# A transformer layer with a product-key expert mixer: moving the splits of the first key pass, the top-k work and the order of picks and row fetches

### Which function is being tuned?

```python
def peer_ffn(h, w_q, sub_keys, u_tab, v_tab):
    q = (ht @ w_q).reshape(T, PEER_HEADS, 2, PEER_HALF)          # 8 heads, 2 x 128 sub-keys
    s = jnp.einsum('thpd,hpnd->thpn', q, sub_keys)
    vals, idx = lax.top_k(s, K)                                  # K = 16, per half
    cand = vals[:, :, 0, :, None] + vals[:, :, 1, None, :]
    top_s, top_pos = lax.top_k(cand.reshape(T, PEER_HEADS, K * K), K)
    ...
    experts = (i1 * PEER_NKEYS + i2).reshape(T, PEER_HEADS * K)  # 128 of 16384 experts per token
    gates = jax.nn.softmax(top_s, axis=-1)
    a = gelu(einsum('td,ted->te', xb, u_tab[eb]), approximate=False)
    y = einsum('te,ted->td', gb * a, v_tab[eb])
```

### What was edited?

The lo parts of u in the first sweep (steps 2 to 127) are computed by GpSimd instead of the vector engine; the two engines count them on two semaphores, and `wait_lo` picks the right one. A pair of heads' top-k takes 6 steps instead of 9, so a token tile takes 27 steps instead of 40, and the five tiles end at step 142 instead of 207. Rows go at an even 12/5 a step in the second sweep (before: 2 a step, and 3 from step 200 on) and 9/5 in the third (before: 7/4). Picks keep 16 ahead of rows, one for each row (before: three for two rows until the first 384 are done, and the last 128 three for two rows from row 316 on). Buffers of gates and choices are four deep, and the loads at the start of the third sweep wait for less before they are issued.

```diff
@@ -57,6 +57,6 @@
 HEADS_LAST = len(HEADS_STAGES)
-STEP_STAGES = ((0, 1), (2,), (3,), (4, 5), (6, 7), (8, 9), (10,), (11,), (12,))
+STEP_STAGES = ((0, 1), (2, 3), (4, 5, 6), (7, 8, 9), (10, 11), (12,))
 PAIR_STEPS = len(STEP_STAGES)
 SOFTMAX_AT = PAIRS_OF_HEADS * PAIR_STEPS
-TOPK_FROM, TOPK_PERIOD = 7, 40
+TOPK_FROM, TOPK_PERIOD = 7, 27
 
@@ -73,4 +73,3 @@
 DENSE_ORDER = (2, 3, 0, 1)
-ROWS_FROM, ROWS_FAST = 134, 200
-PICKS, LATE_PICKS = 4, 316
+ROWS_FROM, PICKS = 134, 4
 
@@ -1110,3 +1109,3 @@
     topk_stage(g, dve, stage, scores, g.tops_a[:, x % 2, heads, :],
-               g.chosen_a[:, x % 2, heads].rearrange("p h k l -> p (h k l)"), g.pairs_read, g.pairs_done)
+               g.chosen_a[:, x % DENSE, heads].rearrange("p h k l -> p (h k l)"), g.pairs_read, g.pairs_done)
 
@@ -1190,4 +1189,4 @@
     late = 2 * N - 1
-    rows = 2 * (min(m, late) - ROWS_FROM + 1) + max(0, min(m, late) - ROWS_FAST + 1)
-    return min(GATHERED * CHOSEN, rows + max(0, m - late) * 7 // 4)
+    rows = 12 * (min(m, late) - ROWS_FROM + 1) // 5
+    return min(GATHERED * CHOSEN, rows + max(0, m - late) * 9 // 5)
 
@@ -1196,6 +1195,3 @@
 
-    if e < 0:
-        return 0
-    early, late = min(EARLY * CHOSEN, 2 * TURN + e * 3 // 2), max(0, e - LATE_PICKS) * 3 // 2
-    return min(GATHERED * CHOSEN, early + late)
+    return min(GATHERED * CHOSEN, 2 * TURN + e + 1) if e >= 0 else 0
 
@@ -1237,5 +1233,5 @@
     g.coef = g.at("coef", 194.25, [P, 2, TURN])
-    g.gates_a = g.at("gates_a", 194.5, [P, 2, HEADS, TOPK])
-    g.chosen_a = g.at("chosen_a", 120, [P, 2, HEADS, TOPK, 2])
-    g.tops_a = g.at("tops_a", 122, [P, 2, HEADS, TOPK])
+    g.gates_a = g.at("gates_a", 38, [P, DENSE, HEADS, TOPK])
+    g.chosen_a = g.at("chosen_a", 120, [P, DENSE, HEADS, TOPK, 2])
+    g.tops_a = g.at("tops_a", 52.5, [P, 2, HEADS, TOPK])
     g.s_work = [g.at(f"s_work{s}", 124 + 2 * s, [P, 2, 2, NKEYS]) for s in range(2)]
@@ -1259,3 +1255,4 @@
     g.raw_in = [sem(f"raw_in{s}") for s in range(RAWS)]
-    g.hi_ready, g.lo_ready, g.tile_done, g.gelu_done = (sem(n) for n in ("hi_ready", "lo_ready", "tile_done", "gelu_done"))
+    g.hi_ready, g.lo_ready, g.lo_ready_dve, g.tile_done, g.gelu_done = (sem(n) for n in (
+        "hi_ready", "lo_ready", "lo_ready_dve", "tile_done", "gelu_done"))
     g.act_stored = [sem(f"act_stored{s}") for s in range(GELUS)]
@@ -1307,6 +1304,17 @@
 
-def split_expert_lo(g, dve, m):
+def split_expert_lo(g, eng, m):
+
+    eng.wait_ge(g.hi_ready, m + 1)
+    done = g.lo_ready if 2 <= m < N else g.lo_ready_dve
+    split_lo(eng, g.lo[m % SPLITS][:], g.raw[m % RAWS][:], g.hi[m % SPLITS][:]).then_inc(done, 1)
 
-    dve.wait_ge(g.hi_ready, m + 1)
-    split_lo(dve, g.lo[m % SPLITS][:], g.raw[m % RAWS][:], g.hi[m % SPLITS][:]).then_inc(g.lo_ready, 1)
+
+def wait_lo(g, eng, m):
+
+    if m < 2:
+        eng.wait_ge(g.lo_ready_dve, m + 1)
+    elif m < N:
+        eng.wait_ge(g.lo_ready, m - 1)
+    else:
+        eng.wait_ge(g.lo_ready_dve, m - N + 3)
 
@@ -1315,3 +1323,3 @@
 
-    pe.wait_ge(g.lo_ready, m + 1)
+    wait_lo(g, pe, m)
     if m >= 2:
@@ -1452,3 +1460,3 @@
     for m in range(2 * N):
-        sp.wait_ge(g.lo_ready, m + 1)
+        wait_lo(g, sp, m)
         load_raw(g, sp, m + RAWS)
@@ -1479,6 +1487,2 @@
             sp.dma_start(g.act_late[m - N], g.gelu[m % GELUS][:]).then_inc(g.act_stored[m % GELUS], 16)
-    for s in range(GELUS):
-        sp.wait_ge(g.act_stored[s], 16 * ((2 * N - 1 - s) // GELUS + 1))
-    sp.wait_ge(g.pairs_done, TOPK_TILES * PAIRS_OF_HEADS)
-    load_gates(g, sp, 1)
     for n in range(N):
@@ -1490,5 +1494,11 @@
             sp.wait_ge(g.cf_ready, n + 1)
+            if n < GELUS:
+                last = 2 * N - GELUS + n
+                sp.wait_ge(g.act_stored[last % GELUS], 16 * (last // GELUS + 1))
             load_dense_act(g, sp, n + ACTS)
-        if n % GROUP == 0 and 1 < n // GROUP + 1 < N // GROUP:
-            sp.wait_ge(g.cf_ready, n)
+        if n % GROUP == 0 and n // GROUP + 1 < N // GROUP:
+            if n == 0:
+                sp.wait_ge(g.tile_done, 2 * N)
+            else:
+                sp.wait_ge(g.cf_ready, n)
             load_gates(g, sp, n // GROUP + 1)
@@ -1570,3 +1580,3 @@
         if x is not None and at == SOFTMAX_AT + 1:
-            exponents(g.gates_a[:, x % 2], x + 1)
+            exponents(g.gates_a[:, x % DENSE], x + 1)
         for s in range(GATHERED):
@@ -1618,3 +1628,3 @@
         pair, step = divmod(at, PAIR_STEPS)
-        gates = g.gates_a[:, x % 2]
+        gates = g.gates_a[:, x % DENSE]
         if pair < PAIRS_OF_HEADS:
@@ -1634,3 +1644,3 @@
                 dve.tensor_copy(g.picked_gates[:, EARLY, :].rearrange("p (h k) -> p h k", k=TOPK), gates)
-                chosen_rows(g, dve, EARLY, g.chosen_a[:, x % 2]).then_inc(g.chosen_ready, 1)
+                chosen_rows(g, dve, EARLY, g.chosen_a[:, x % DENSE]).then_inc(g.chosen_ready, 1)
 
@@ -1700,3 +1710,3 @@
             coefficients(m + 2 - 2 * N)
-        if m + 2 < 3 * N:
+        if N <= m + 2 < 3 * N:
             split_expert_lo(g, dve, m + 2)
@@ -1712,2 +1722,4 @@
             compare(gate_batch(m + 2))
+        if m == N:
+            dve.wait_ge(g.tile_done, N)
         topk_steps(m)
@@ -1761,2 +1773,4 @@
 
+    for m in range(2, N):
+        split_expert_lo(g, pool, m)
     pool.wait_ge(g.chosen_ready, 1)
@@ -1780,4 +1794,4 @@
             pe.wait_ge(g.s_out, QTILES)
-        chosen = g.chosen_a[:, x % 2].rearrange("p h k l -> p (h k) l")
-        for n, src in enumerate((chosen[:, :, 0], chosen[:, :, 1], g.gates_a[:, x % 2].rearrange("p h k -> p (h k)"))):
+        chosen = g.chosen_a[:, x % DENSE].rearrange("p h k l -> p (h k) l")
+        for n, src in enumerate((chosen[:, :, 0], chosen[:, :, 1], g.gates_a[:, x % DENSE].rearrange("p h k -> p (h k)"))):
             last = pe.transpose(g.sps_all[:, 0, n, :], src, g.ident)
```

### Where does the old version spend its time?

How to read it: one execution, slowest core, us unless ns; L and a number is a source line. 1 busy time by engine, 2 the same in 40 slices (tenths; PEclk the granted TensorE clock), 3 DMA queues, 4 the chain that set the end, 5 groups by cost and what they waited for, 6 DMA issues and landing times.

```text
span 3142.9 us, 42846 instructions
## 1 busy us (share of the span) xinstructions
PE 2855.5 (91%) x15980; PEld 2599.8 (83%) x15980; DVE 2183.0 (69%) x3710; ACT 1232.3 (39%) x2286; POOL 1287.8 (41%) x1033
## 2 busy tenths in 40 slices
PE   3995689999999999999999988787898988899998
PEld 2883477889999999999999987777897777688887
DVE  6344653778668778587878776556677766788886
ACT  3123255223347767643544443323432222232222
POOL 0000010000000000388777877777745888754440
PEclk8996699999999999999999998898999999999999
DMA  6420022214556566588888887777899888999994
GB/s 244 180 78 8 28 101 112 66 59 146 182 176 209 201 199 207 187 267 276 281 289 273 276 274 233 255 243 233 305 408 340 302 302 283 321 370 360 371 362 177
DMA packets 326282, 721.54 MB, mean 230 GB/s; under 512 B 41920, under 2 KB 157760, under 8 KB 324288
## 3 DMA queue, kind: packets, MB, share of 16 engines
q1 hardware_dynamic: 235968, 450.12, 41.2%
q0 software_dynamic: 90112, 268.76, 25.4%
HBM read 604.45 MB, written 114.29 MB: 229 GB/s over the span
## 4 chain that ended last, share of the span: by engine, by line
PE 34%; POOL 30%; issue 9%; DMA 4%; DVE 4%; ACT 1%; SPq 1%; DVEq 0%; ACTq 0%
POOL picked_act L1751 18%; PE mix L1332 15%; POOL rows L1758 12%; PE sps_all L1810 7%; PE mix L1810 6%; PE mix L109 5%; DMA rows<-in_v,eidx 2%; SPq L1297 1%; DVE lo L99 1%; PE sps_all L1792 1%; ACT onehot L1526 1%; PE sps_all L1417 1%; DMA raw<-in_u 1%; DVE ys L1664 1%; DMA gate_d<-free_lo 1%
## 5 line engine op out<-in xcount | busy, mean ns | idle before, releaser
L1332 PE MATMUL mix<-a_hi,hi 128*128 128x320 f32 (+1 forms) x3072 | 827.1, 324 | 82.8 <-DVE lo L99 81.8
L1751 POOL DMA_INDIRECT picked_act<-act_early,aidx x384 | 463.3, 1207 | 997.6 <-DMA act_late<-gelu 880.9
L1664 DVE SCALAR_TENSOR_TENSOR ys<-rows,coef,ys 128x1024 f32<-128x1024 f32 x504 | 637.2, 1284 | 329.9 <-DMA rows<-in_v,eidx 287.2
L1332 PE MATMUL mix<-a_lo,hi 128*128 128x320 f32 (+1 forms) x3072 | 821.9, 322 | 0.0
L1332 PE MATMUL mix<-a_hi,lo 128*128 128x320 f32 (+1 forms) x3072 | 820.3, 322 | 0.0
L1758 POOL DMA_INDIRECT rows<-in_v,eidx x512 | 646.2, 1262 | 354.1 <-DVE ys L1664 223.3
L99 DVE TENSOR_TENSOR lo<-raw,hi 128x1024 fp32r<-128x1024 f32 x384 | 469.3, 1222 | 259.7 <-ACT hi L94 259.6
L1332 PEld LDWEIGHTS mix<-a_hi,hi 128*128 128x128 f32 x3072 | 545.5, 192 | 91.7 <-DVE lo L99 90.5
L94 ACT ACTIVATE hi<-raw 128x1024 fp32r<-128x1024 f32 x384 | 404.6, 1054 | 447.6 <-PE mix L1810 400.5
L1332 PEld LDWEIGHTS mix<-a_lo,hi 128*128 128x128 f32 x3072 | 547.2, 192 | 0.0
L1332 PEld LDWEIGHTS mix<-a_hi,lo 128*128 128x128 f32 x3072 | 546.5, 192 | 0.0
(11 more groups left out here) (265 smaller groups left out, 3950.9 us busy)
## 6 DMA issues: line engine op xcount, KB each, us to landing
raw<-in_u SPq DMA_DIRECT2D x256, 512.0 KB, 4.7
raw<-in_v SPq DMA_DIRECT2D x128, 512.0 KB, 5.8
act_late<-gelu SPq DMA_DIRECT2D x128, 320.0 KB, 5.0
act_in<-act_late SPq DMA_DIRECT2D x128, 256.0 KB, 6.8
act_early<-gelu SPq DMA_DIRECT2D x128, 192.0 KB, 1.8
gate_d<-free_lo SPq DMA_DIRECT2D x19, 1024.0 KB, 6.8
gt<-gate_d SPq DMA_DIRECT2D x64, 256.0 KB, 7.1
free_lo<-gate_d SPq DMA_DIRECT2D x64, 256.0 KB, 7.1
```

Source lines behind the costliest of these rows:

```text
L1332: done = pe.matmul(dst, w, a[:, k, cols], start=first, stop=last)
L1664: dve.scalar_tensor_tensor(sums, row, coef, sums, ALU.mult, ALU.add).then_inc(g.rows_done, 1)
L1751: pool.indirect_dma_start(out=g.picked_act[:, e:e + 1], out_offset=None, in_=act_tables[e // (EARLY * CHOSEN)], in_offset=bass.IndirectOff ...
```

### How fast was the old version?

| | before |
|---|---|
| median of the runs | 3142.22 us |
| the profiled execution's own time | 3144.68 us |
| its span in the profile | 3142.9 us |
| PE (matmul) busy | 2855.5 us, 91% |
| DVE busy | 2183.0 us, 69% |
| ACT busy | 1232.3 us, 39% |
| POOL busy | 1287.8 us, 41% |
| granted TensorE clock, mean | 0.954 |

### Faster or slower?

Change in run time: -3.9%.

The changed kernel takes 3015.27 us (median of 8 runs, 3009.89 to 3023.55) against 3139.39 us for the kernel before in the same runs: a ratio of 0.9608, 95% interval 0.9593 to 0.9622, so 124 us less. The profiled execution has a span of 3011.8 us. PE is busy 2809.2 us (93%), DVE 2174.8 us (72%), ACT 1235.1 us (41%), POOL 1617.8 us (54%); the mean granted TensorE clock is 0.972.

The account below looks back on a forecast made before the run. It took the first sweep as bound by TensorE, the second's slow stretch by GpSimd's picks and rows, and the third as near its DMA limit: 3142 - 80 - 10 + 17 = 3069 us, range 3030 to 3115 us.

Parts of the forecast that it names:

- the slow steps: Second sweep: 40 steps at 10 us, held by GpSimd's picks and rows, would cost about 7.6 us each, 96 us less.
- The second sweep, forecast -80 us: Second sweep: 96 us less from its slow 40 steps, some 15 us given back for higher DMA load, so -80.
- 15 us were given back: Second sweep: higher DMA load from 2.4 rows a step, share already 0.83 at two, costs some 15 us.
- The third sweep, forecast +7 us in all: Third sweep: -10 us for loads issued earlier at its start, +17 us for added rows and picks.
- earlier loads: Start of the third sweep: loads issued earlier there give -10 us.
- more rows and picks: Third sweep: 8 more rows cost 12 us, some 75 picks done earlier before another 5 or so: +17 us.
- DMA is near its limit: Third sweep: DMA share 0.89 taken as near the limit, so 8 more 512 KB rows cost about 1.5 us each.
- The first sweep, forecast 0: First sweep: bound by TensorE, so taking 1.22 us a step of lo off the vector engine shortens nothing: 0 us.
- it should stay hidden: First sweep: GpSimd's 3.15 us subtraction fits under a roughly 4.5 us step with two steps of lead, costing 0.
- The strongest way to the other side: First sweep: GpSimd's subtractions and denser top-k hinder each other, lo over 5.3 us, 100 us more, about 3170; slower overall 0.09.

### Why the prediction came out wrong

The direction was right and the size was not: 3069 us with a range of 3030 to 3115 us was forecast, 3015 us was measured, 124 us less than before instead of 73. Three steps failed: the gain of the slow steps in the second sweep was sized too small and taken for the only one there, a DMA limit was put on the third sweep that did not hold it, and the loss in the first sweep was put at nothing.

**The main cause.** The change is faster because rows and picks now come at an even pace that GpSimd can keep. In the second sweep GpSimd needs 1.43 to 1.55 us for each indirect operation (a pick or a row). Before, from step 200 to about step 237, it was asked for 3 rows and 4.5 picks a step, 7.5 operations, while a step of TensorE's work lasts 7.3 us. It did 279 operations in 400 us, 1.43 us each, and so these steps took 10.53 us each. The vector engine waited for rows, the lo part of the next tile stood behind them in its program, and TensorE waited for that; TensorE's mean granted clock in these 400 us was 0.90. With 4.8 operations a step the same steps took 7.34 us each, at full clock, 121.0 us less for the 38 of them. With the new pace alone put into the kernel before, the second sweep fell from 1069.9 to 931.2 us and the kernel took 2986.19 us (0.952 of before). With the old pace alone put back into the change it took 3146.97 us (1.004 of before). The pace is the order of rows and of picks together; one without the other was not tried.

**The second sweep, forecast -80 us, measured -138.7 us.** The mechanism was right: GpSimd's operations over a step's time, in the steps with three rows. The term was mis-sized in three places, and its 59 us alone carry the time out of the range.
- For the slow steps 96 us were forecast, 40 steps from 10 to 7.6 us each; 38 steps from 10.53 to 7.34 us each gave 121.0 us. The 10 us were read from 1900 to 2300 us, but the slow steps ran from 1831 to 2231 us, so that clear steps were averaged in. The 7.6 us were read from 1500 to 1700 us, where TensorE stood a little, too (busy 196.12 of 200 us).
- Nothing was counted outside the slow steps. The 72 steps ahead of them gave 7.8 us and the 17 behind them 9.9 us. Ahead of them 5 operations a step were asked for. This alone did not hold TensorE up: with the old pace kept and only the rest changed, the same 72 steps took 528.7 us, as with the whole change; with the new pace alone and the top-k left among them they did, too. So both together, the top-k and 5 operations a step, cost these 7.8 us. With the old pace kept and the rest changed the whole second sweep took 1046.7 us instead of 1069.9.
- 15 us were given back for a DMA load that would rise from 0.83. No run shows such a cost: the share rose to 0.92, and TensorE was busy 200.00 of 200 us, at full clock.

**The third sweep, forecast +7 us in all (-10 for earlier loads, +17 for more rows and picks), measured -20.2 us.** The step that failed is "DMA is near its limit", from which 17 us more were forecast for 8 more rows and 75 more picks. Before, the slow middle of this sweep was held by GpSimd's pace again. Windows of the third sweep, kernel before (the stretch and its length; busy us and number of instructions of PE, PEld, DVE, ACT and POOL; granted clock, DMA share, GB/s):

```profile
2464.60:2564.60 100.00, 89.75 (x371) 72.32 (x370) 69.55 (x78) 24.66 (x30) 80.80 (x64) 0.95 0.87 294
...
2764.60:2864.60 100.00, 100.00 (x443) 82.77 (x442) 83.54 (x92) 28.44 (x36) 46.99 (x34) 1.00 1.00 369
```

Changed kernel:

```profile
2353.70:2453.70 100.00, 96.57 (x422) 78.39 (x420) 79.09 (x87) 28.69 (x35) 81.41 (x62) 1.00 0.97 347
2453.70:2553.70 100.00, 92.42 (x393) 74.99 (x393) 78.03 (x85) 27.73 (x34) 82.01 (x60) 0.97 0.94 330
```

Before, with picks at three for two rows, GpSimd made 64 operations in 100 us at a DMA share of 0.87, and TensorE did 371 matmuls; once the picks were over it did 443 at a share of 1.00. So a share of 0.89 was no limit. With one pick a row the demand is 3.6 operations a step instead of 4.4, and TensorE does 392 to 422 in the five windows from 2353.7 to 2853.7 us. With the old pace put back alone the third sweep took 776.9 us against 758.1 us, and with the new pace put alone into the kernel before it took 762.4 us against 778.3 us. So the pace accounts for 16 to 19 of the 20 us. The earlier loads, forecast at 10 us, gave nothing that shows: with the old order put back alone the third sweep took 757.9 us and the kernel 3018.99 us (0.962 of before, 0.9593 to 0.9651, against the change's 0.961). They do remove one wait of 9.1 us; that a later, bound part of the sweep takes it back is likely and was not shown. Whether the part that is left is held by GpSimd (60 to 62 operations in 100 us) or by DMA (share 0.94 to 0.98) was not tried. From 2453 to 2853 us GpSimd waited 0.3 us for the vector engine, and one of its operations lasted about 1.35 us in the mean, where it was 1.2 us in the second sweep.

**The first sweep, forecast 0, measured +34.6 us.** The step that failed was "it should stay hidden". It was argued from the length of GpSimd's subtraction, 3.15 us in a step of 4.5 us, and that part was right: it took 2.5 us, and TensorE waited for it 0.4 us in the whole sweep. What was left out is what it does to the vector engine. The strongest way to the other side named that the two engines hinder each other, but only as a slower lo and 100 us. In fact lo stayed fast and the vector engine's own instructions waited: from 750 to 1300 us its compares had a mean of 2.04 us instead of 1.22. Over five lines of the top-k and gate work these delays come to about 113 us (50 x 0.82 for the compares, 17 x 0.72 for a match of 128x1088, 18 x 1.20, 17 x 1.23 and 17 x 1.04 for two tiny copies and a tensor-scalar). They come on top of top-k work that is half as dense again, so the one-hot matrices, which TensorE needs for the gates, came late: TensorE stood 23.6 us in 10 waits, and its granted clock was 0.96 from 900 to 1250 us where it had been 1.00. Three runs separate the two ingredients (the kernel before has 556.3 us). GpSimd's lo with the old top-k: first sweep 553.4 us. The dense top-k with lo on the vector engine: 567.3 us. The dense top-k with GpSimd's subtractions cut to an eighth of their columns: 550.3 us. Both together: 590.9 us.

**In sum**, -7 + 34.6 - 138.7 - 20.2 = -131 us by the profiled executions. The errors of the second (59 us) and third sweep (27 us) outweighed that of the first (35 us), and 3015 us fell below the range. That the forecast was not further off is luck: the first sweep's loss, which it had at nothing, cancelled part of the other two errors. GpSimd's lo parts, which the change begins with, are a loss of 24 us beside its dense top-k (590.9 against 567.3 us for the first sweep). The new pace with lo and top-k left as before took 2986 us, and the change with the sparse top-k of before, GpSimd's lo parts kept, 2977 us. The ratios are 0.952 and 0.950, and their intervals overlap, but the four runs of each, taken side by side, do not (2982.07 to 2990.49 and 2976.24 to 2981.55 us). So the rest of the change may be worth some us where the vector engine has room; which part of it was not tried.

### What carries over to other kernels?

Count an engine's demand per step (operations times its measured time per operation, gaps included) against the step's time in every stretch with its own rate; where a stream is issued in order, a burst over the capacity makes the step as long as its operations take (here 7.4 operations of 1.43 us, 10.5 us), and an even rate just below it cost nothing here (4.8 a step, TensorE busy 200.00 of 200 us). Before work is moved from the vector engine to GpSimd, ask not only whether it fits there but which vector instructions run beside it. Here compares and matches with two SBUF inputs and tiny copies and a tiny tensor-scalar became up to 2.2 us longer beside a GpSimd instruction of 2.4 us, which cost nothing with the vector engine busy 65% of the time and 24 us in the first sweep with it busy 85%. A wait that is removed ahead of a stretch held by something else may give nothing: 9.1 us less of waiting did not show in the length of the sweep here.

### What did the runs show of the hardware that was not expected?

- A 128x1024 subtraction with two SBUF inputs took 2.49 us on GpSimd (mean of 126), 1.22 us on the vector engine. Four of the same shape had taken 3.15 us on GpSimd in an earlier stage of the kernel, so the price of an operation there is not fixed.
- Beside it, a vector copy of 128x2 elements took 1.35 us in the mean instead of 0.15, and a compare up to 3.43 us instead of 1.22; a reduction (1.29 us) and an addition with a PSUM input (1.22 us) were not touched. With GpSimd's instruction cut to 0.53 us the longest compare was 1.42 us. That the vector instruction waits for the end of GpSimd's is how the timeline reads; no run forced a single pair.
- GpSimd's indirect operations came at one in 1.43 to 1.55 us in the second sweep, at DMA shares from 0.74 to 0.92. A pick (4 bytes in each of 128 partitions) kept GpSimd as long as a row (512 KB): 1.19 and 1.15 us in the mean before, from 1900 to 2300 us, and about 0.3 us lay between two operations.
- The granted clock fell where TensorE had idle time: its mean was 0.89 from 1900 to 2100 us before, where PE was busy 157 of 200 us, and 1.00 in the same stretch with the changed kernel, where PE was busy all the time.
